# Per-layer input and last norm as one stage: the norm's factor multiplied in behind the products, squares summed token by token

**Trace summary.** One profiled execution on the slowest core, in us unless ns is written; L12 is line 12 of the kernel. 1 busy time (PEld: TensorE's weight loads), 2 busy tenths in 40 slices (PEclk: granted clock), 3 DMA queues, 4 the chain that ended last, 5 costly groups with the idle time before them and its releaser, 6 DMA issues. The chain is left out here.

```text
span 2363.3 us, 24834 instructions
## 1 busy us (share of the span) xinstructions
PE 2133.0 (90%) x8879; PEld 1588.1 (67%) x8879; DVE 1359.9 (58%) x2817; ACT 360.4 (15%) x743; POOL 546.1 (23%) x516
## 2 busy tenths in 40 slices
PE   6958989967999989999769999997998999989997
PEld 4745677735888857677557777775666666666776
DVE  2006477752463089699997777775555455555432
ACT  1001156630010101211111221221000000000011
POOL 1001000031000000332343333333344354444200
PEclk9979999976579999999989999998999999999998
DMA  3151131032032422788689999898999999999721
GB/s 124 48 92 44 61 107 45 27 86 93 27 123 72 143 97 81 283 270 294 233 290 347 356 330 361 331 358 319 346 354 343 345 383 378 382 338 356 259 93 42
DMA packets 210225, 511.84 MB, mean 217 GB/s; under 512 B 19789, under 2 KB 106453, under 8 KB 208438
## 3 DMA queue, kind: packets, MB, share of 16 engines
q1 hardware_dynamic: 146358, 294.72, 36.0%
q0 software_dynamic: 60288, 213.96, 24.2%
q10 hardware_dynamic: 3456, 1.57, 0.2%
HBM read 460.45 MB, written 49.72 MB: 216 GB/s over the span
## 5 line engine op out<-in xcount | busy, mean ns | idle before, releaser
L1892 PE MATMUL ex_ps<-proj,ex_ring 128*128 128x320 f32 x2048 | 570.7, 442 | 54.5 <-DMA ex_ring<-in_v 54.5
L1837 PE MATMUL ex_ps<-h,ex_ring 128*128 128x320 f32 x2048 | 570.2, 435 | 8.5 <-DMA ex_ring<-in_uT 8.5
L1892 PEld LDWEIGHTS ex_ps<-proj,ex_ring 128*128 128x128 f32 x2048 | 397.5, 195 | 227.4 <-DMA ex_ring<-in_v 60.2
L1837 PEld LDWEIGHTS ex_ps<-h,ex_ring 128*128 128x128 f32 x2048 | 385.2, 191 | 160.1 <-DMA ex_ring<-in_uT 9.7
L2054 DVE TENSOR_TENSOR proj<-proj 128x320 f32<-128x320 f32 x128 | 54.4, 487 | 289.5 <-DMA proj<-scratch_a 267.1
L1999 DVE SCALAR_TENSOR_TENSOR gx_sum<-proj,gx_sum 128x1024 f32<-128x1024 f32 x120 | 154.1, 1284 | 8.4
L1745 POOL DMA_INDIRECT scores<-in_u,at_last x26 | 30.7, 1182 | 502.7 <-POOLq L1496 407.9
L1981 DVE CUSTOM_DVE_ANT_0 proj<-proj,gx_tokens 128x1024 f32<-128x1024 f32 x120 | 143.6, 1221 | 2.9 <-DMA proj<-in_u,at_upper 2.6
L1745 POOL DMA_INDIRECT proj<-in_u,at_last x76 | 87.7, 1154 | 195.6 <-DVE proj L1981 181.3
L379 PE MATMUL gate_ps<-h,work 128*128 128x260 f32 x512 | 120.6, 390 | 3.3 <-DMA work<-in_w_t 3.3
L1926 ACT ACTIVATE proj<-proj 128x2 f32<-128x2 f32 x100 | 20.4, 204 | 671.9 <-DVE proj L1981 671.8
(11 more groups left out here) (370 smaller groups left out, 2803.3 us busy)
## 6 DMA issues: line engine op xcount, KB each, us to landing
ex_ring<-in_uT SPq DMA_DIRECT2D x128, 512.0 KB, 5.7
ex_ring<-in_v SPq DMA_DIRECT2D x128, 512.0 KB, 7.8
scratch_a<-ex_gelu SPq DMA_DIRECT2D x128, 160.0 KB, 5.7
scratch_w<-proj SPq DMA_DIRECT2D x10, 2048.0 KB, 10.9
proj<-scratch_a SPq DMA_DIRECT2D x32, 640.0 KB, 12.9
proj<-scratch_w SPq DMA_DIRECT2D x32, 640.0 KB, 14.3
work<-in_w_t SPq DMA_DIRECT2D x37, 512.0 KB, 3.6
mg_ring<-in_w_q SPq DMA_DIRECT2D x32, 512.0 KB, 3.4
```

The lines of the kernel that those rows point to most:

```text
L1837: last = nc.tensor.matmul(y[:, bank(n), 0:TD], u[:, n % UR, k, :], xn[:, k, 0:TD], start=(k == 0), stop=(k == DC - 1))
L1892: last = nc.tensor.matmul(y[:, m, 0:TD], ring[:, (E1 + e) % UR, m * P:(m + 1) * P], H[e // EG % 2][:, e % EG, :], start=(e == 0), stop=(e ...
```

**Timings so far.**

- time, median of 3 executions: 2361.18 us (2359.29 to 2371.97)
- profiled execution: time, span: 2364.91 us, 2363.3 us
- busy: PE, PEld, DVE, ACT, POOL: 2133.0, 1588.1, 1359.9, 360.4, 546.1 us
- mean granted TensorE clock: 0.929
- per-layer stage begins (first square): 2250.83 us
- last norm begins (first square): 2339.72 us
- one weight tile of 512 KB in an earlier ring (`mg_ring`), from issue to landing: 3.4 us
- the first four tiles of 640 KB here, issued together, median: 6.4 us

**Reference program.**

```python
def rmsnorm(x, g):
    xf = x.astype(jnp.float32)
    y = xf * lax.rsqrt(jnp.mean(xf * xf, axis=-1, keepdims=True) + EPS)
    return (y * g.astype(jnp.float32)).astype(x.dtype)

def decoder_layer(x, p, ...):
    ...
    x = x + peer(rmsnorm(x, g_ffn).reshape(B * T, D_MODEL), ...).reshape(B, T, D_MODEL)
    x = x + jax.nn.sigmoid(rmsnorm(x, g_ple) @ w_ple_gate) * (p @ w_ple_proj)
    return x, k, v, ik, S

def reference(...):
    ...
    y_prompt = rmsnorm(xp, g_final)
    y_sample = rmsnorm(xs, g_final)
```

**Modification.**

- The two stages become one, `finish`. The first norm's factor is no longer put into `h`: VectorE writes `h = x * g_ple`, TensorE multiplies that by the gate weights, and VectorE multiplies the logits in PSUM by the token's factor (`rt`) before the sigmoid, one more pass per output tile.
- The squares are added up over the 8 channel tiles on VectorE (a tree for the first norm, one addition per output tile for the last). Then `sums` has the tokens as the stationary operand and one column of ones as the moving one: five matmuls, whose result is a [128, 5] tile with one token per partition. Root and reciprocal work on that tile, and `spread` brings it back to all partitions as [128, 520] with five matmuls against the identity.
- The last norm's squares are taken tile by tile as the residual additions end, and its scaling reads the factor from PSUM.
- TensorE takes the logits first and the inputs' product of a tile behind the next tile's logits. The first weight tile is loaded ahead of `pT`.

```diff
+class Root:
+    def __init__(self, nc, c, sq, total, root, inv, sem, ps_sum):
...
+        self.starts = [t * P for t in range(NT)] + [N - P]
+
+    def sums(self, pe):
+        pe.wait_ge(self.s_total, 1)
+        for t, n0 in enumerate(self.starts):
+            last = self.nc.tensor.matmul(self.ps_sum[:, t:t + 1], self.total[:, n0:n0 + P], self.c.ones[:, 0:1],
+                                         start=True, stop=True)
+        last.then_inc(self.s_sum, 1)
+
+    def roots(self, act):
+        act.wait_ge(self.s_sum, 1)
+        self.nc.scalar.activation(self.root, self.ps_sum, ACT.Sqrt, scale=1.0 / D,
+                                  bias=self.c.eps[:, 0:1]).then_inc(self.s_root, 1)
+
+    def invert(self, dve):
+        dve.wait_ge(self.s_root, 1)
+        self.nc.vector.reciprocal(self.inv, self.root).then_inc(self.s_inv, 1)
+
+    def spread(self, pe, out):
+        pe.wait_ge(self.s_inv, 1)
+        for t in range(NT):
+            self.nc.tensor.matmul(out[:, t * P:(t + 1) * P], self.inv[:, t:t + 1].to_broadcast([P, P]), self.c.ident[:, :],
+                                  start=True, stop=True)
+        self.nc.tensor.matmul(out[:, TP:N], self.inv[:, NT:NT + 1].to_broadcast([P, P]), self.c.ident[:, P - TS:P],
+                              start=True, stop=True).then_inc(self.s_spread, 1)
...
         @block.sync
         def _(sp):
-            sp.dma_start(pT[:, :, :], I["pT"]).then_inc(s_i, 16)
             for n in range(DC):
                 if n >= RING:
-                    sp.wait_ge(s_p, n - RING + 1)
+                    sp.wait_ge(s_pb, n - RING + 1)
                 sp.dma_start(ring[:, n % RING], I["w_gp"][n]).then_inc(c.slots.sems[n % RING], 16)
+                if n == 0:
+                    sp.dma_start(pT[:, :, :], I["pT"]).then_inc(s_i, 16)
+            for k in range(0, DC, 2):
+                sp.wait_ge(s_y, k + 2)
+                sp.dma_start(dst[:, k:k + 2, :], h[:, k:k + 2, :]).then_inc(s_o, 16)
...
         @block.tensor
         def _(pe):
-            norm.sums(pe)
-            pe.wait_ge(s_i, 16)
-            for n in range(DC):
...
+            def logits(n):
                 pe.wait_ge(*c.slots.landed(n))
                 if n >= 2:
-                    pe.wait_ge(s_g, n - 1)
...
+                    pe.wait_ge(s_lg, n - 1)
+                for k in range(DC):
+                    if n == 0:
+                        pe.wait_ge(s_xg, k + 1)
+                    for j in range(2):
+                        last = nc.tensor.matmul(pa[:, n % 2, j, 0:HALF], ring[:, n % RING, k, :],
+                                                h[:, k, j * HALF:(j + 1) * HALF], start=(k == 0), stop=(k == DC - 1))
+                last.then_inc(s_pa, 1)
+
+            def inputs(n):
+                pe.wait_ge(s_i, 16)
+                if n >= 1:
+                    pe.wait_ge(s_gd, n)
...
+                last.then_inc(s_pb, 1)
+
+            logits(0)
+            first.sums(pe)
+            logits(1)
+            first.spread(pe, flat_b)
+            pe.wait_ge(s_rt, 1)
+            inputs(0)
+            for n in range(2, DC):
+                logits(n)
+                inputs(n - 1)
+            inputs(DC - 1)
+            final.sums(pe)
+            final.spread(pe, flat_a)
 
         @block.scalar
         def _(act):
-            norm.squares(act)
+            for k in range(DC):
+                nc.scalar.activation(sq[:, k, :], x[:, k, :], ACT.Square).then_inc(s_sq, 1)
+            first.roots(act)
+            act.wait_ge(first.s_spread, 1)
+            nc.scalar.copy(rt[:, :], flat_b[:, 0:N]).then_inc(s_rt, 1)
             for n in range(DC):
...
+                act.wait_ge(s_lg, n + 1)
+                nc.scalar.activation(lg[:, n % 2, :], lg[:, n % 2, :], ACT.Sigmoid).then_inc(s_sg, 1)
+                if n == DC - 1:
+                    nc.scalar.activation(idle[:, :], c.eps[:, 0:1], ACT.Sqrt)
+                act.wait_ge(s_x, n + 1)
+                if n == 0:
+                    act.wait_ge(first.s_sum, 1)
+                nc.scalar.activation(sq[:, n, :], x[:, n, :], ACT.Square).then_inc(s_fq, 1)
+            final.roots(act)
 
         @block.vector
         def _(dve):
-            norm.scale(dve)
...
+            for k in range(DC):
+                nc.vector.tensor_scalar(h[:, k, :], x[:, k, :], c.small["g_ple"][:, k:k + 1], None,
+                                        ALU.mult).then_inc(s_xg, 1)
+            dve.wait_ge(s_sq, DC)
+            for i, m in enumerate((DC // 2, DC // 4, DC // 8)):
+                if i:
+                    dve.wait_ge(s_tree, i)
+                nc.vector.tensor_tensor(sq[:, 0:m, :], sq[:, 0:m, :], sq[:, m:2 * m, :], ALU.add).then_inc(
+                    s_tree if m > 1 else first.s_total, 1)
+            first.invert(dve)
+            dve.wait_ge(s_rt, 1)
+
+            def gate(n):
+                dve.wait_ge(s_sg, n + 1)
+                dve.wait_ge(s_pb, n + 1)
                 if n >= 2:
                     dve.wait_ge(s_x, n - 1)
...
+                nc.vector.tensor_tensor(halves(gd[:, n % 2, :]), pb[:, :, 0:HALF], halves(lg[:, n % 2, :]),
+                                        ALU.mult).then_inc(s_gd, 1)
+                dve.wait_ge(s_gd, n + 1)
                 nc.vector.tensor_tensor(x[:, n, :], x[:, n, :], gd[:, n % 2, :], ALU.add).then_inc(s_x, 1)
+
+            def sum_up(n):
...
+                nc.vector.tensor_tensor(sq[:, 0, :], sq[:, 0, :], sq[:, n, :], ALU.add).then_inc(
+                    s_sum if n < DC - 1 else final.s_total, 1)
+
+            for n in range(DC):
+                dve.wait_ge(s_pa, n + 1)
...
+                nc.vector.tensor_tensor(halves(lg[:, n % 2, :]), pa[:, n % 2, :, 0:HALF], halves(rt[:, :]),
+                                        ALU.mult).then_inc(s_lg, 1)
+                gate(n)
+                if n >= 2:
+                    sum_up(n - 1)
+            sum_up(DC - 1)
+            final.invert(dve)
+            dve.wait_ge(final.s_spread, 1)
             dve.wait_ge(s_x, DC)
...
+            for k in range(DC):
+                nc.vector.scalar_tensor_tensor(out=h[:, k, :], in0=x[:, k, :], scalar=c.small["g_final"][:, k:k + 1],
+                                               in1=flat_a[:, 0:N], op0=ALU.mult, op1=ALU.mult).then_inc(s_y, 1)
```

More of the change, by code:

```diff
@@ L2066, in experts, with finish @@
         nc.release_semaphore(sem)
-def per_layer_input(nc, I, c, xn, x):
+class Root:
+    def __init__(self, nc, c, sq, total, root, inv, sem, ps_sum):
+        self.nc, self.c, self.sq, self.total, self.root, self.inv = nc, c, sq, total, root, inv
+        self.ps_sum = ps_sum
+        self.s_total, self.s_sum, self.s_root, self.s_inv, self.s_spread = (
+            sem(k) for k in ("squares_added", "sums", "roots", "inverted", "spread"))
+        self.starts = [t * P for t in range(NT)] + [N - P]
[19 more added lines that the diff above has]
+                              start=True, stop=True).then_inc(self.s_spread, 1)
+def finish(nc, I, c, x, h, dst):
     RING = 4
@@ L2076, in per_layer_input @@
         pT = a.sb("pl_p", [P, PC, N])
-        sg = a.sb("pl_sig", [P, 2, N])
+        lg = a.sb("pl_logit", [P, 2, N])
         gd = a.sb("pl_gated", [P, 2, N])
+        sq = a.sb("pl_sq", [P, DC, N])
+        rt = a.sb("pl_root", [P, N])
+        tiny = a.sb("pl_tiny", [P, 4, NT + 1])
+        idle = a.sb("pl_idle", [P, 1])
         pa = a.ps("pl_ps_a", [P, 2, 2, 512])
-        pb = a.ps("pl_ps_b", [P, 2, 2, 512])
-        norm = Norm(nc, c, 1, "g_ple", a.sb("pl_sq", [P, DC, N]), a.sb("pl_root", [P, N])[:, :], pa[:, 0, :, 0:HALF])
-        s_i, s_p, s_s, s_g, s_x = (a.sem("pl_" + k) for k in ("p_loaded", "products", "sigmoid", "gated", "added"))
+        pb = a.ps("pl_ps_b", [P, 2, 512])
+        pm = a.ps("pl_ps_sum", [P, 2, 512])
+        flat_a = pa[:, 0].rearrange("p a b -> p (a b)")
+        flat_b = pb[:, :, :].rearrange("p a b -> p (a b)")
+        first = Root(nc, c, sq, sq[:, 0, :], tiny[:, 0, :], tiny[:, 1, :], lambda k: a.sem("pl_" + k), pm[:, 0, 0:NT + 1])
+        final = Root(nc, c, sq, sq[:, 0, :], tiny[:, 2, :], tiny[:, 3, :], lambda k: a.sem("fin_" + k), pm[:, 1, 0:NT + 1])
+        s_i, s_xg, s_sq, s_tree, s_rt, s_pa, s_pb, s_lg, s_sg, s_gd, s_x, s_fq, s_sum, s_y, s_o = (
+            a.sem("pl_" + k) for k in ("p_loaded", "x_gained", "squared", "tree", "root_kept", "logits", "inputs",
+                                       "logits_scaled", "sigmoid", "gated", "added", "squared_again", "squares_so_far",
+                                       "y_scaled", "y_stored"))
         block = ctx.enter_context(nc.Block())
@@ L2093, in _ @@
+            sp.wait_ge(s_o, 16 * DC // 2)
         @block.tensor
         def _(pe):
-            norm.sums(pe)
-            pe.wait_ge(s_i, 16)
-            for n in range(DC):
+            def logits(n):
                 pe.wait_ge(*c.slots.landed(n))
                 if n >= 2:
-                    pe.wait_ge(s_g, n - 1)
```

(54 more changed lines are left out.)

**Effect.** The kernel needs nearly the same time, 0.47% less.

| | before | changed |
|---|---|---|
| time, median of 20 executions each | 2365.85 us (2349.02 to 2383.55) | 2355.10 us (2342.50 to 2370.47) |
| profiled execution: time, span | 2364.91, 2363.3 us | 2363.89, 2362.3 us |
| last stretch, from the per-layer norm's first square to the span's end | 112.5 us | 97.3 us |

The ratio of the times is 0.9953, with a 95% interval of 0.9932 to 0.9975: 11.1 us faster, between 5.9 and 16.1 (the two medians lie 10.75 us apart). The median of before over 20 executions is 4.7 us above the one over three that the prediction had.

The account below looks back on a forecast made before the run. TensorE was taken to bound the stage except at its ends, where it waits for norms. The chain summed to an end at 2347 to 2350 us, 13 to 16 earlier; from the median 2361.2 it predicted 2347.0, range 2341 to 2354.

Parts of the forecast that it names:

- first weight tile there, first product: Start of the joined stage: the first weight tile, issued at 2251.2 us, should land near 2254.6.
- second logits done: TensorE early in the stage: second logits end at 2272.9 us, after first logits near 2264.5 and sums 2265.9.
- inputs of the last tile but one done: Middle of the stage on TensorE: six rounds of 8.7 us, after the first inputs at 2276.7, end at 2328.8.
- then up to the last partial sum: After the six rounds: VectorE and ScalarE passes up to the last norm's last partial sum, 6.4 us.
- last sums: Last norm's short sum matmuls on TensorE: 1.2 to 2.5 us.
- root and reciprocal: Last norm, between its sums and the spread: root and reciprocal together 0.5 us.
- spread over the partitions: Last norm: spreading its factor, 1.2 to 2.5 us.
- eight scalings: Last norm's scaling: 5.46 us as before, or up to 6.0 with PSUM as source.
- last store's 3.1 us: End of the kernel: the last store takes 3.1 us, up to the span's end.
- 6 us at half clock: Start of the logits: after TensorE idles some 4 us, the next 6 us run at half clock.
- added VectorE passes: Two more passes per output tile; four take 2.8 us beside 8.7 of products, off the path except in the last round.
- strongest case on the other side: One-column matmuls cost 8.7 us per 40, three hand-overs 3 us each: gain gone, about 2364 us; slower had 0.03.

**Why the prediction was right about the stretch and wrong about the time.**

**The main cause of the outcome.** The norms at the two ends of the last stretch hold the path for less time, and the stretch shrank from 112.5 us to 97.3 (112.3 and 95.9 in a second pair of profiles). As a ratio of times the whole change is 0.9953 (0.9932 to 0.9975), 11.1 us, and 0.9939 (0.9912 to 0.9966) when it was run again. Both intervals hold the 15.1 us of the stretch (0.9936).

The first norm and the products give 6.1 us of the 15.1. By the two traces 10.2 us of long sums and a wait of 3.3 for the scaled `h` are gone. In their place stand 3.2 us more before the first product (3.9 instead of 0.7), 1.2 of short sums, 1.9 for spreading and copying the factor and 0.9 of waiting ahead of the last product; that comes to 6.3. No run separates the short sums from the start of the logits on `x * g_ple` without waiting for the norm.

The last norm gives 9.0 us: 7.9 for sums (2.3 us instead of 10.2), 3.2 for a reciprocal over 5 columns instead of 520 and 0.4 for the root, less 2.3 for spreading the factor over the partitions again and 0.1 of waiting.

In the full kernel with the old, separate last norm put back the stretch was 106.0 us, 6.4 less than with the old ending and 8.7 more than with the new one. This split has a blur from the clock: in that profile the first 32 logit instructions took 10.3 us instead of 8.9, and the last norm's old sums 9.0 instead of 10.2. From the last product's end on the old last norm took 24.5 us there and 26.2 in the kernel before, against 17.2 for the new one, so its part is 7.3 to 9.0 us.

**The path, part by part, held.** The prediction laid the new order out as a chain. Its forecasts and the measured values, in us from the stage's first square:

| | forecast | measured |
|---|---|---|
| first weight tile there, first product | 3.8 | 3.9 |
| second logits done | 22.1 | 20.9 |
| inputs of the last tile but one done | 78.0 | 77.2 |
| then up to the last partial sum | 6.4 | 6.3 |
| last sums | 1.2 to 2.5 | 2.3 |
| root and reciprocal | 0.5 | 0.5 |
| spread over the partitions | 1.2 to 2.5 | 2.3 |
| eight scalings | 5.46 to 6.0 | 5.42 |

With the last store's 3.1 us these terms come to 95.9 to 99.0 us, and the traces show 97.3 and 95.9. Some of the agreement is luck. The prediction issued the first weight tile 0.4 us after the first square and gave it 3.4 us, the time of a smaller tile (512 KB); in the new order it was issued with the first square and took 3.85 us, and the two errors cancel. It allowed 6 us at half clock at the start of the logits, so 9.9 us for the first 32 of them; in five profiles with the new start they took 8.9, 8.7, 10.3, 9.8 and 9.8. In the first of these the clock was back at 0.91 some 3.2 us after the first product.

The added VectorE passes stayed off the path up to the last round, as forecast. The strongest case on the other side was that the 40 short instructions cost as much as long ones and three hand-overs drop the clock. Ten of the short ones took 1.17 us at full clock and 2.29 at half clock, where ten long ones take 2.2 and about 4.2. Of the hand-overs, the start of the stretch and the last norm ran at 0.50; between the first norm's spreading and the next products the clock stayed at 1.00. The 2364 us of that case was also too high by its own terms: it added the full price of the short instructions and of all three hand-overs, though the sum held 4.8 to 7.4 us for the former and one of the latter already, which leaves about 10 us or less to add and not 17.7.

**The step that failed: from the stretch to the time.** The prediction took 14.2 us off 2361.2, the median of three executions, and gave a range from 2341 to 2354. Over 20 executions the kernel before has a median of 2365.85 us, 4.7 more, and single ones lie between 2349 and 2384. With that base the same 14.2 us would have led to 2351.7, inside the range. The measured median, 2355.1, is another 3.4 us above this. So of the error of 8.1 us, 4.7 are the base, and 3.4 the difference between the forecast gain and the measured one (10.75 us between the medians), which the interval of the gain, 5.9 to 16.1, does not tell from zero. The chances had 0.70 on more than half a per cent; the measured 0.47% lies just inside the band of no change, and the second measurement, 0.61%, outside it.

**What scatters.** It is the experts, whose part of the program the change does not touch. With them left out, four executions lay within 1.4 us (old ending) and 2.5 us (new), where ten to twenty of a full kernel spread over 13 to 35. In five profiles of full kernels, identical up to the last stretch, the experts' second pass took 609, 612, 619, 625 and 625 us from its first to its last matmul's start. TensorE's waits for the weight stream in it, in the same order, were 50.7, 54.5, 58.3, 62.6 and 63.3 us. The waits grew by 12.6 of the 16 us, while the start of the pass moved by 3.4 us only. Why the stream is slower in one execution than in another, the traces don't show.

**What the clock does to the gain.** The old sums for the first norm took 10.2 us in both profiles of the full kernel before, since the granted clock fell to 0.50 (1.2 GHz) just after TensorE had ended the experts, while 1.5 us of idle time passed. With the experts left out, the same 32 instructions took 7.3 us, as the clock stayed at 1.00 (2.4 GHz) through 3.0 us of idle time. There the stretch shrank by 9.9 us only (108.1 to 98.2), and the time by 11.4. Of the 5.2 us between the two gains of the stretch, 2.9 are these first sums, 1.2 the last norm's old sums (9.0 us there instead of 10.2), and 0.9 the new ending, whose first logits met more of the half clock there. So some 4 us of the 15 in the full kernel are what the half clock added to the long sums. The Trainium skill, "TensorE: Matmul & The Clock Gate", section "What's actually happening", says that the engine is at 1.2 GHz unless recent activity has released it, and that the moment of the change varies from run to run. The traces agree: the last ten sum instructions took 2.29 us in one profile of the changed kernel and 1.28 in another.

**What stays open.** Three comparisons of full kernels gave less than the stretches did: 11.1 us against 15.1, 14.4 against 16.5, and with the old last norm 3.6 against 6.4. Each difference is within its interval, and the last of these gains, 0.9985 (0.9963 to 1.0007), is not told from nothing, but all have the same sign. Taken together, the 72 recorded executions of the kernel before have a mean of 2366.5 us and the 32 of the changed one 2354.8. The difference is 11.7 us; an estimate of its interval from their scatter is 8.6 to 14.8, which falls short of the 15.1 us of the stretch. That estimate treats all executions as alike, and the means of the four groups of before differ by 3.2 us among themselves.

Both profiles of the changed kernel show a late start of the stretch (2265.0 and 2262.7 us, against 2250.8, 2255.6 and 2249.6) and the longest second passes of the experts (both 625 us). Both were executions above their own kernel's median, by 8.8 and 3.0 us, which explains part. That the change costs 2 to 4 us ahead of its stretch is neither shown nor excluded, and no run shows by what it could. Without the experts nothing of the kind was seen: the stretch began 1.7 us earlier there.

**What to carry to other kernels.**

Forecast a change to one stage as a difference in that stage's length, read the scatter of the rest from several executions before putting a time and a range on it, and let the range be at least that wide; here the stretch lay inside its forecast of 3 us' width in both profiles, and 4.7 of the 8.1 us by which the time was off came from a base of three executions, in a program whose single ones span 35 us. Adding the squares over the channel tiles on VectorE, and then summing over partitions with the data as the stationary operand and one column of ones as the moving one, turns 520-column work for TensorE's moving operand, ScalarE's root and VectorE's reciprocal into 5 columns; even with the spreading back it was worth 7 to 9 us in an exposed norm. A factor per token commutes with the product, so the product need not wait for it; that costs nothing on the path as long as the extra pass per tile hides behind the products (here VectorE's four passes take 2.8 us beside 8.8 of products).

**What the runs showed of the hardware.**

- In a gap of 1.47 us behind small matmuls (16 instructions of 8 columns in 1.90 us) the clock fell to 0.50, in both profiles of the kernel before. In a gap of 3.00 us behind 128-column ones it stayed at 1.00. The length of the gap alone did not tell it.
- VectorE's one-input pass was faster than the two-input one on tiles of the same size: eight `TENSOR_SCALAR` on 520 float32 columns took 3.29 us together, 0.41 each, a `TENSOR_TENSOR` 0.70. The Trainium skill, "VectorE: DVE Perf Modes", section "The perf-mode tier table", gives twice the rate for the former in float32. The trace agrees in kind, with 1.7 times over whole instructions.
- Reading one operand from PSUM instead of SBUF cost nothing in the scaling: eight passes took 5.42 us from PSUM and 5.46 from SBUF.
